# A diffusion block in f32 on one Trainium2 core: 120 of 168 modulation parts computed by DVE during the feed-forward stages

## The chip, the core and the metric

The kernel runs on one core of one Trainium2 chip. Its engines are TensorE (PE in the profile; PEld is its weight load), VectorE (DVE), ScalarE (ACT), GpSimd (POOL) and SyncE (SP, which issues most DMAs); each runs its own instruction list and waits on semaphores. The metric is the device time of one execution in microseconds, the median of several runs. Everything is computed in f32.

## The reference

Two blocks run one after the other over 256 image tokens and 256 context tokens, 1024 channels. The first is a gated-DeltaNet mixer with a pooling mixer. The second has two layers, each of feed-forward, mixer (a short convolution in layer 0, latent attention in layer 1), feed-forward. Ahead of every one of these stages stands a norm whose gain and shift depend on a conditioning vector, and behind it a gate that does too:

```python
def adaln_chunks(cond, w_mod, b_mod):
    m = jax.nn.silu(cond) @ w_mod + b_mod
    return jnp.split(m[:, None, :], N_MOD, axis=-1)      # 9 vectors a layer

def pre(h, g, shift, scale):
    return rms_norm(h, g) * (1 + scale) + shift

def swiglu(h, w1, w3, w2):
    return (jax.nn.silu(h @ w1) * (h @ w3)) @ w2
...
    mx = adaln_chunks(c, w_mod[i], b_mod[i])
    mc = adaln_chunks(c_ctx[None], w_mod[i], b_mod[i])
    h_x = h_x + 0.5 * mx[2] * ffn1(pre(h_x, g_norm[i, 0], mx[0], mx[1]))
    ...
    h_x = h_x + mx[5] * ox                                # the mixer, on mx[3], mx[4]
    h_x = h_x + 0.5 * mx[8] * ffn2(pre(h_x, g_norm[i, 2], mx[6], mx[7]))
```

The change concerns `silu(cond) @ w_mod`: two conditioning rows (c for the image, c_ctx for the context) times modulation matrices of 1024 rows and 3072 columns (first block) and 2 x 9216 columns (second block). Each number of the vectors is a sum over 1024 rows.

## The kernel before

**Stages.** The program goes through: start (the first modulation vectors), the first block's input projection ("in"), its recurrence (eight rounds, L1383 to L1450 on TensorE, about 329 to 617 us of the profile), its output projection ("out", 617 to 709), then feed-forward 0 (from 721), short convolution ("sc", from 1094), feed-forward 1 (from 1281), feed-forward 2 (from 1662), latent attention ("mla", from 2041) and feed-forward 3 (from 2220, image tokens alone). Activations lie with channels on the 128 partitions and up to 512 tokens along the free axis.

**Weights.** All projection weights come as one stream of chunks of 128x1024 (eight tiles of 128x128). SP loads them into `w_raw`, a ring of three (`RING`); ACT writes a rounded high half `w_hi` (L772, `split_ahead`); POOL subtracts it for the low half `w_lo` (L520); TensorE multiplies each tile three times (`product3`: low weight by high input at L544, high by high at L545, high by low at L548) into one of six PSUM banks.

**A feed-forward** runs in two halves (a hardware loop, `Fori`, on each engine). A half has 22 up groups of one chunk (gate and value projection in turn for f = 0 to 10; the first four groups are interleaved, `FFN_FIRST`) and 8 down groups of 11 tiles. For each f, ACT applies SiLU to the gate's bank (L1966), DVE multiplies with the value's bank (`prod`, L2018), ACT rounds that to `g_hi` (L1956), DVE makes `g_lo` (L2009). In DVE's order `low(f-1)` follows `prod(f)`. The down products of tile k need `g_hi` and `g_lo` of f = k. DVE then adds each down group to the residual `h` with the gate (`dve_residual`, L1980) and squares it for the next norm.

**Modulation.** The vectors are made in 11 groups of 2048 columns. A group has 16 parts (the last has 8): a part is 128 rows by 1024 columns, loaded by SP. On TensorE, `mod_part` (L588) takes the silu of the conditioning as weights of 128x32 and runs two matmuls of 512 columns for each part, one on each of two column strips of 32 (a group uses four strips of bank `MOD_BANK`), adding up over eight row blocks k. The trace shows two records for each matmul. When all parts of a group are done, ACT copies the bank (`act_mod_copy`, L614), TensorE transposes it in four matmuls (`mod_turn`, L599), and DVE adds the bias into `mods` (`dve_mod_bias`, L622). Gains and gates of a norm are computed from `mods` by DVE (`dve_gain`, `dve_gate`).

Where the 10 x 16 + 8 = 168 parts stand on TensorE: 16 at the start; 96 in the recurrence, 12 a round, in four blocks (`MOD_SLOTS`: "first" 2, "half" 3, "last" 3, "key" 4; the order is written out by hand, block after block, and the key block ends the round); 56 "late" ones: 21 in the first group of the output stage at its tiles k = 10 to 15 (`LATE_OUT`), and 35 in the norms ahead of sc (9), feed-forward 1 (9), feed-forward 2 (9) and mla (8) (`LATE_TURNS`). Their buffers are `mod_raw` (three), together with `w_raw` a ring of six in the recurrence, and `late`, a ring of nine. SP issues their loads in between the chunks' loads, in one queue.

**Norms.** Between stages TensorE sums DVE's squares (`norm_sum`), DVE and ACT make the reciprocal root, TensorE spreads it over the partitions (`norm_spread`), and for each k DVE scales, ACT writes `n_hi` (L743), DVE `n_lo` (L696).

Of the kernel before, what the change touches and what calls it, by code (L numbers as in the profile page):

```python
# [19 lines left out]
ALU = mybir.AluOpType  # L20
# [69 lines left out]
class Cols:  # L90
# [16 lines left out]
    N = SEL + 15  # L107
# [99 lines left out]
def two_block_kernel(nc, stream, modstream, tokens, ctx2, conds, cols_in, consts_in, rope_tab, count_in, out):  # L207
# [59 lines left out]
    with Scope() as s:  # L267
# [8 lines left out]
        with Scope() as s2:  # L276
            late = s2("late", [P, LATE_RING, CHUNK])
        gb = s("gb", [64, T])
# [78 lines left out]
    mod_used = sem("mod_used")  # L357
    mod_copied = sem("mod_copied")
# [57 lines left out]
    def mod_buffer(p):  # L416

        if p < MOD_EARLY:
            return mod_raw[:, p % 3, :], mod_full[p % 3], 16 * (p // 3 + 1)
        if p < MOD_LATE:  # L420
            n, slot = divmod(p - MOD_EARLY, RECUR_RING)
            room = mod_raw[:, slot, :] if slot < 3 else w_raw[:, slot - 3, :]
            return room, recur_full[slot], 16 * (n + 1)
        n, slot = divmod(p - MOD_LATE, LATE_RING)
        return late[:, slot, :], late_full[slot], 16 * (n + 1)
# [32 lines left out]
    def sp_program(sp):  # L458
# [2199 lines left out]
```

## Time and profile before

| | us |
|---|---|
| three runs | 2431.41, 2426.44, 2426.08 |
| median | 2426.44 |
| the profiled execution, its own time | 2429.39 |
| its span in the trace | 2427.6 |
| TensorE busy | 2303.7 (95%) |
| TensorE's weight loads | 1829.4 (75%) |
| DVE busy | 952.8 (39%) |
| ACT busy | 785.6 (32%) |
| POOL busy | 1027.7 (42%) |
| DMA moved | 297.37 MB, 122 GB/s in the mean |

Busy shares are means over stages that differ: the recurrence is an exchange between TensorE and DVE, the feed-forward stages are long rows of products. So a place is read in the timeline (start and duration in us, engine, instruction; in brackets how long its engine had been idle and what released it) and in the windows, which give for a stretch what each engine was busy, with the granted clock of TensorE (PEclk, 1.00 is 2.4 GHz, 0.50 is 1.2 GHz). In the groups of costly instructions, the last columns say how long the engine stood idle just ahead of them and who ended that.

### The profile page before, as it was taken

How to read it: one execution, taken by the hardware profiler on the slowest of the kernel's cores; microseconds unless marked ns; L12 is line 12 of the kernel's file. 1: busy time of each engine (PE TensorE's matmuls, PEld its weight loads, DVE VectorE, ACT ScalarE, POOL GpSimd, SP SyncE). 2: the span in 40 equal slices, each digit the busy share in tenths (PEclk: the TensorE clock that was granted, in tenths of full speed). 3: DMA queues.
4: the chain of work that ended last, by engine and by line, in shares of the span. 5: the costliest groups of instructions: out<-in, count | busy, mean ns of one | idle time of the engine just before them, and what ended most of it. 6: DMA issues, size and time to landing. Idle time of an engine off the chain costs nothing.

```text
span 2427.6 us, 36791 instructions
## 1 busy us (share of the span) xinstructions
PE 2303.7 (95%) x14268; PEld 1829.4 (75%) x14268; DVE 952.8 (39%) x1611; ACT 785.6 (32%) x1239; POOL 1027.7 (42%) x473
## 2 busy tenths in 40 slices
PE   6998789999879999999999999999999999898999
PEld 2688766767658888887887888887888887547999
DVE  4468646765551131135364121124122114755212
ACT  2443423333323212213223222223222222434443
POOL 0446512323424444443443444443444443304888
PEclk8999879999989999999999999999999999989999
DMA  7334425544543433233432433232433332203655
GB/s 248 91 101 130 148 96 190 178 157 171 216 153 130 130 96 91 90 95 102 150 96 87 165 96 92 91 96 80 164 96 96 96 95 71 76 0 94 184 181 182
DMA packets 82681, 297.37 MB, mean 122 GB/s; under 512 B 9072, under 2 KB 11504, under 8 KB 82288
## 3 DMA queue, kind: packets, MB, share of 16 engines
q1 hardware_dynamic: 82400, 295.03, 37.7%
q8 instruction: 107, 1.75, 0.3%
q10 hardware_dynamic: 144, 0.34, 0.0%
q14 instruction: 30, 0.25, 0.0%
HBM read 294.28 MB, written 1.05 MB: 122 GB/s over the span
## 4 chain that ended last, share of the span: by engine, by line
issue 52%; PE 22%; POOL 19%; DVE 5%; ACT 1%; POOLq 1%; DVEq 0%; ACTq 0%
POOL w_lo L520 19%; PE bank L544 4%; PE bank L548 4%; PE bank L545 4%; PE bank L588 2%; PE bank L1296 1%; PE bank L1307 1%; DVE box L1075 1%; PE bank L919 1%; PE bank L1261 1%; PE bank L1279 0%; PE bank L1252 0%; DVE boxr L1105 0%; DVE boxr L1075 0%; DVE gdn_outer L1646 0%
## 5 line engine op out<-in xcount | busy, mean ns | idle before, releaser
L520 POOL TENSOR_TENSOR w_lo<-w_raw,w_hi 128x1024 fp32r<-128x1024 f32 x383 | 935.4, 2447 | 1175.0 <-ACT w_hi L772 1174.7
L544 PE MATMUL bank<-n_hi,w_lo 128*128 128x512 f32 (+1 forms) x2216 | 799.5, 361 | 31.7 <-POOL w_lo L520 19.5
L548 PE MATMUL bank<-n_lo,w_hi 128*128 128x512 f32 (+1 forms) x2216 | 790.0, 357 | 0.6 <-DVE n_lo L696 0.3
L545 PE MATMUL bank<-n_hi,w_hi 128*128 128x512 f32 (+1 forms) x2216 | 787.3, 355 | 0.0
L772 ACT CAST w_hi<-w_raw 128x1024 fp32r<-128x1024 f32 x383 | 401.2, 1049 | 775.1 <-PE bank L548 768.3
L544 PEld LDWEIGHTS bank<-n_hi,w_lo 128*128 128x128 f32 x2216 | 423.1, 191 | 114.0 <-issue 43.1
L548 PEld LDWEIGHTS bank<-n_lo,w_hi 128*128 128x128 f32 x2216 | 422.7, 191 | 69.0 <-DVE n_lo L696 2.4
L545 PEld LDWEIGHTS bank<-n_hi,w_hi 128*128 128x128 f32 x2216 | 424.8, 192 | 62.6
L2018 DVE TENSOR_TENSOR prod<-silu,bank 128x512 f32<-128x512 f32 (+1 forms) x88 | 54.6, 621 | 727.4 <-PE bank L548 720.1
L544 PE MATMUL bank<-g_hi,w_lo 128*128 128x512 f32 (+1 forms) x768 | 285.2, 371 | 1.1 <-DVE g_lo L2009 1.1
L548 PE MATMUL bank<-g_lo,w_hi 128*128 128x512 f32 (+1 forms) x768 | 283.4, 369 | 0.0
L545 PE MATMUL bank<-g_hi,w_hi 128*128 128x512 f32 (+1 forms) x768 | 282.0, 367 | 0.0
L1980 DVE SCALAR_TENSOR_TENSOR h<-bank,gates,h 128x256 f32<-128x256 f32 x136 | 60.7, 481 | 301.3 <-PE bank L548 301.2
L548 PEld LDWEIGHTS bank<-g_lo,w_hi 128*128 128x128 f32 x768 | 144.0, 188 | 28.2
L544 PEld LDWEIGHTS bank<-g_hi,w_lo 128*128 128x128 f32 x768 | 144.2, 188 | 27.5 <-DVE g_lo L2009 1.5
L545 PEld LDWEIGHTS bank<-g_hi,w_hi 128*128 128x128 f32 x768 | 144.6, 188 | 26.8
L1966 ACT ACTIVATE silu<-bank 128x512 f32<-128x512 f32 (+1 forms) x88 | 47.7, 544 | 287.9 <-PE bank L548 287.9
L1574 POOL TENSOR_TENSOR gdn_t<-gdn_inner,consts 128x256 f32<-128x256 f32 x16 | 13.1, 816 | 177.3 <-DVE gdn_inner L1628 177.3
L1036 DVE SCALAR_TENSOR_TENSOR conv<-bank,cols,conv 128x508 f32<-128x508 f32 (+3 forms) x96 | 63.0, 659 | 60.7 <-ACT conv L976 58.1
L2009 DVE TENSOR_TENSOR g_lo<-prod,g_hi 128x512 fp32r<-128x512 f32 (+1 forms) x88 | 83.1, 946 | 1.7 <-ACT g_hi L1956 1.5
L752 DVE TENSOR_TENSOR nt<-h 128x512 f32<-128x512 f32 (+1 forms) x77 | 78.6, 1021 | 2.6
L588 PE MATMUL bank<-mod_raw,cond 128*32 128x512 f32 x256 | 61.6, 688 | 18.9 <-DMA mod_raw<-in_modstream 18.9
(315 smaller groups left out, 2017.9 us busy)
## 6 DMA issues: line engine op xcount, KB each, us to landing
w_raw<-in_stream SPq DMA_DIRECT2D x383, 512.0 KB, 3.6
mod_raw<-in_modstream SPq DMA_DIRECT2D x64, 512.0 KB, 5.4
late<-in_modstream SPq DMA_DIRECT2D x56, 512.0 KB, 4.6
w_raw<-in_modstream SPq DMA_DIRECT2D x48, 512.0 KB, 5.2
h<-in_tokens SPq DMA_DIRECT2D x1, 2048.0 KB, 10.2
consts<-in_consts SPq DMA_DIRECT2D x1, 1152.0 KB, 10.0
h<-in_ctx SPq DMA_DIRECT2D x1, 1024.0 KB, 7.5
out<-h SPq DMA_DIRECT2D x8, 128.0 KB, 3.4
```

The costliest lines, as they stand in the source:

```text
L520: nc.gpsimd.tensor_tensor(w_lo[:, slot, :], w_raw[:, slot, :], w_hi[:, slot, :].bitcast(F32), ALU.subtract).then_inc(w_lo_ready, 1)
L544: nc.tensor.matmul(out_ap, wl, hi, start=start, stop=False)
L545: nc.tensor.matmul(out_ap, wh, hi, start=False, stop=False)
L548: return nc.tensor.matmul(out_ap, wh, lo, start=False, stop=stop)
L588: last = nc.tensor.matmul(bank[MOD_BANK][32 * j:32 * j + 32, :], cond[:, which, k, :], room[:, jj * 512:(jj + 1) * 512], start=(k == 0), s ...
L752: square = nc.vector.tensor_tensor(nt[:, k % 2, s_], h[:, k, s_], h[:, k, s_], ALU.mult)
L772: nc.scalar.copy(w_hi[:, c % RING, :], w_raw[:, c % RING, :]).then_inc(w_hi_ready, 1)
L1036: ins = nc.vector.scalar_tensor_tensor(acc[:, :, to], src[:, :, of], col(Cols.CONV + ci * CONV + j), acc[:, :, to], ALU.mult, ALU.add)
L1966: nc.scalar.activation(silu[:, f % 2, 0:w], bank[(g0 + g) % BANKS][:, 0:w], ACT.Silu).then_inc(gate_ready, 1)
L1980: last = nc.vector.scalar_tensor_tensor(h[:, d, s_], bank[g % BANKS][:, s_], gates[:, gate, d, c:c + 1], h[:, d, s_], ALU.mult, ALU.add)
L2009: nc.vector.tensor_tensor(g_lo[:, f, 0:w], prod[:, f % 2, 0:w], g_hi[:, f, 0:w].bitcast(F32), ALU.subtract).then_inc(hid_lo, 1)
L2018: nc.vector.tensor_tensor(prod[:, f % 2, 0:w], silu[:, f % 2, 0:w], bank[g % BANKS][:, 0:w], ALU.mult).then_inc(groups_read, 2)
```

## The change

Of the 168 parts 48 stay on TensorE: 16 at the start and four in each round of the recurrence (`MOD_ROUND` 4, "first" 2 and "last" 2; the "half" and "key" blocks are gone, with their copies and turns). The other 120 (groups 3 to 10) are computed by DVE inside feed-forward 0, 1 and 2. None are left in the output stage and in the norms.

For a part, `dve_late` issues two instructions of 128x1024, one for each conditioning row c: the part's rows times the row's number of `cond`, added to `late_acc` (`scalar_tensor_tensor`, L650; for k = 0 a plain product, `tensor_scalar`, L648). `late_acc` so holds sums over k for each of the 128 partitions. At a group's end TensorE adds up the partitions: `late_sum` (L629) multiplies it by selector columns (24 columns more in `Cols`), two matmuls for each of the four strips, into the strip's two rows of `MOD_BANK`; copy, turn and bias follow as before.

`late_plan` gives the places. In feed-forward 0 and 1, "first" (16 parts) is two parts behind each of f = 0 to 7 of half 0; "second" is two behind f = 10, one behind each of the eight down groups, and two behind each of f = 0 to 2 of half 1; "third" is two behind each of f = 5 to 10 of half 1 and two behind each of its first two down groups. Feed-forward 2 has "first" and a "short" group of eight parts (f = 10, and downs 0 to 5, half 0). The sums stand ahead of groups 19 (half 0), 9 and 26 (half 1); in feed-forward 2 ahead of 19 and 5 (half 1). In DVE's order the parts of f stand behind `low(f-1)`, and those of f = 10 ahead of `low(10)`. `late` is a ring of five, `late_acc` exists once: the first part of a group waits for the sum of the group before. The halves of feed-forwards 0 to 2 are written out on TensorE, ACT and DVE instead of looped. SP's queue takes the late parts in between the stream of a feed-forward; the first three chunks of the output stage are loaded early in the recurrence, since `w_raw` no longer serves parts there.

```diff
-MOD_ROUND = 12
-RECUR_RING, LATE_RING = 6, 9
+MOD_ROUND = 4
+RECUR_RING, LATE_RING = 3, 5
...
-LATE_OUT = {10: 4, 11: 4, 12: 4, 13: 4, 14: 3, 15: 2}
-OUT_TURN = 15
-LATE_TURNS = {("sc", 0): (3, 3, 3, None), ("ffn", 1): (2, 0, 7, 8), ("ffn", 2): (5, 4, 0, 9), ("mla", 0): (4, 4, 0, 10)}
+    first = [slot for slot in ups[0:8] for _ in range(2)]
+    second = [ups[10]] * 2 + downs[0:8] + [slot for slot in ups[HALF:HALF + 3] for _ in range(2)]
+    third = [slot for slot in ups[HALF + 5:2 * HALF] for _ in range(2)] + [downs[8]] * 2 + [downs[9]] * 2
+    short = [ups[10]] * 2 + downs[0:6]
...
+    LATE_SUM[n_, 0, 19], LATE_COPY[n_, 0, 20], LATE_TURN[n_, 0, 23], LATE_BIAS[n_, 0, 24] = (g_,) * 4
...
     def load_late(sp, q):
 
+        g, half, k = LATE_ORDER[q]
         if q >= LATE_RING:
-            sp.wait_ge(mod_used, MOD_LATE + q - LATE_RING + 1)
-        load_mod(sp, MOD_LATE + q)
+            sp.wait_ge(late_used, q - LATE_RING + 1)
+        sp.dma_start(late[:, q % LATE_RING, :], modstream[g * MOD_PARTS + 2 * k + half]).then_inc(late_full[q % LATE_RING], 16)
...
+    def late_sum(pe, g):
+
+        pe.wait_ge(late_used, LATE_LAST[g])
+        pe.wait_ge(mod_copied, g)
+        for j in range(4 if g < MOD_GROUPS - 1 else 2):
+            for c in range(2):
+                last = nc.tensor.matmul(bank[MOD_BANK][32 * j:32 * j + 32, :], col(Cols.SEL + 7 - c, 32),
+                                        late_acc[:, c, j, :], start=(c == 0), stop=(c == 1))
+        last.then_inc(late_summed, 1)
...
+    def dve_late(dve, *slot):
+        for g, half, k in LATE_SLOTS.get(slot, ()):
+            q = late_next[0]
             late_next[0] += 1
+            dve.wait_ge(late_full[q % LATE_RING], 16 * (q // LATE_RING + 1))
+            if q:
+                dve.wait_ge(late_used, q)
+            if half == k == 0 and g > LATE_GROUP0:
+                dve.wait_ge(late_summed, g - LATE_GROUP0)
+            part = late[:, q % LATE_RING, :]
+            for c in range(2):
+                acc = late_acc[:, c, 2 * half:2 * half + 2, :].rearrange("p a b -> p (a b)")
+                if k == 0:
+                    last = nc.vector.tensor_scalar(acc, part, cond[:, 1, k, c:c + 1], None, ALU.mult)
+                else:
+                    last = nc.vector.scalar_tensor_tensor(acc, part, cond[:, 1, k, c:c + 1], acc, ALU.mult, ALU.add)
+            last.then_inc(late_used, 1)
...
-    MOD_SLOTS = {"first": 2, "half": 3, "last": 3, "key": 4}
+    MOD_SLOTS = {"first": 2, "last": 2}
...
                 if f:
                     low(f - 1)
+                late(half, 2 * f + 1, "up", f)
             low(HALF - 1)
             for d in range(KT):
                 dve_residual(dve, key, 2 * HALF, gate, w, d, half * MARKS, half * HALF_GROUPS, squares)
+                late(half, 2 * HALF + d, "down", d)
```

On DVE, the end of a first half's up groups in feed-forward 0, and the first residual behind it (`prod` and `g_lo` are the product and the low half of one f, the register instructions count the loop), in the order before:

```order
L2018 TENSOR_TENSOR prod<-silu,bank 128x512
L2009 TENSOR_TENSOR g_lo<-prod,g_hi 128x512
L2014 REGISTER_ALU
L2015 REGISTER_ALU
L2018 TENSOR_TENSOR prod<-silu,bank 128x512
L2009 TENSOR_TENSOR g_lo<-prod,g_hi 128x512 x2
L1978 REGISTER_ALU
L1980 SCALAR_TENSOR_TENSOR h<-bank,gates,h 128x256 x2
```

and now:

```order
L2062 TENSOR_TENSOR prod<-silu,bank 128x512
L2053 TENSOR_TENSOR g_lo<-prod,g_hi 128x512
L2062 TENSOR_TENSOR prod<-silu,bank 128x512
L2053 TENSOR_TENSOR g_lo<-prod,g_hi 128x512
L648 TENSOR_SCALAR late_acc<-late,cond 128x1024 x2
L650 SCALAR_TENSOR_TENSOR late_acc<-late,cond,late_acc 128x1024 x2
L2053 TENSOR_TENSOR g_lo<-prod,g_hi 128x512
L2019 SCALAR_TENSOR_TENSOR h<-bank,gates,h 128x256 x2
```

Four operations of 128x1024, two parts, have come in between the last two low halves; f = 8 and 9 have none.

On TensorE, the first round of the recurrence from the level that the "half" block followed to the one that the "last" block stands in (L1383, L1395, L1400, L1409 and L1419 are the recurrence's own small products, L588 the parts, from buffers `mod_raw` and `w_raw`), before:

```order
L1383 MATMUL bank<-gdn_outer,gdn_at 32x32 x16
L588 MATMUL bank<-mod_raw,cond 32x512 x2
L588 MATMUL bank<-w_raw,cond 32x512 x4
L1395 MATMUL bank<-gdn_t,gdn_outer 32x32 x4
L1400 MATMUL bank<-gdn_outer,gdn_t 32x32 x8
L1395 MATMUL bank<-gdn_t,gdn_outer 32x32 x4
L1400 MATMUL bank<-gdn_outer,gdn_t 32x32 x8
L1409 MATMUL bank<-gdn_outer,gdn_at 64x64 x8
L588 MATMUL bank<-w_raw,cond 32x512 x2
L588 MATMUL bank<-mod_raw,cond 32x512 x4
L1419 MATMUL bank<-gdn_outer,gdn_t 64x64 x8
```

and now:

```order
L1415 MATMUL bank<-gdn_outer,gdn_at 32x32 x16
L1426 MATMUL bank<-gdn_t,gdn_outer 32x32 x4
L1431 MATMUL bank<-gdn_outer,gdn_t 32x32 x8
L1426 MATMUL bank<-gdn_t,gdn_outer 32x32 x4
L1431 MATMUL bank<-gdn_outer,gdn_t 32x32 x8
L1440 MATMUL bank<-gdn_outer,gdn_at 64x64 x8
L608 MATMUL bank<-mod_raw,cond 32x512 x4
L1450 MATMUL bank<-gdn_outer,gdn_t 64x64 x8
```

The six matmuls of the "half" block are gone, and the "last" block has four where it had six.

On TensorE, feed-forward 0, ahead of group 19 of the first half (L564, L565 and L568 are the three products of a tile, L629 the sum), now:

```order
L568 MATMUL bank<-n_lo,w_hi 128x512
L629 MATMUL bank<-late_acc,cols 32x512 x8
L564 MATMUL bank<-n_hi,w_lo 128x512
L565 MATMUL bank<-n_hi,w_hi 128x512
L568 MATMUL bank<-n_lo,w_hi 128x512
```

where products followed on products. All eight matmuls of a sum stand in one row, strip by strip, with the products of group 19 behind them.

## Rows read from the trace of the kernel before

**Rows 1.** The page's busy line: us, share of the span, instructions of each engine.

```profile
PE 2303.7 (95%) x14268; PEld 1829.4 (75%) x14268; DVE 952.8 (39%) x1611; ACT 785.6 (32%) x1239; POOL 1027.7 (42%) x473
```

**Rows 2.** Costliest groups: out<-in xcount | busy, mean ns | idle before, its releaser.

```profile
L520 POOL TENSOR_TENSOR w_lo<-w_raw,w_hi 128x1024 fp32r<-128x1024 f32 x383 | 935.4, 2447 | 1175.0 <-ACT w_hi L772 1174.7
L544 PE MATMUL bank<-g_hi,w_lo 128*128 128x512 f32 (+1 forms) x768 | 285.2, 371 | 1.1 <-DVE g_lo L2009 1.1
```

**Rows 3.** The same view, two groups of DVE in the recurrence.

```profile
L1740 DVE COPY gdn_xt<-bank 64x256 f32<-64x256 f32 x16 | 6.8, 422 | 27.1 <-PE bank L1419 26.9
L1730 DVE COPY gdn_outer<-bank 32x128 f32<-32x128 f32 x16 | 4.6, 286 | 8.1 <-PE bank L1395 7.9
```

**Rows 4.** Timeline, first round of the recurrence, key block: start, us, engine, instruction, [wait, releaser].

```profile
364.80 0.11 PEld L588 LDWEIGHTS bank<-mod_raw,cond 128*32 128x32 f32 x2
364.82 0.12 PEld L588 LDWEIGHTS bank<-mod_raw,cond 128*32 128x32 f32 x2
...
365.25 0.13 PEld L588 LDWEIGHTS bank<-w_raw,cond 128*32 128x32 f32 x4 [0.30 <-issue]
365.26 1.46 PE L588 MATMUL bank<-w_raw,cond 128*32 128x512 f32 x10
...
366.82 0.31 PEld L1296 LDWEIGHTS bank<-gdn_outer,gdn_inner 64*64 64x64 f32 x8 [1.00 <-DVE gdn_inner L1631]
```

**Rows 5.** Timeline of the output stage, TensorE and DVE.

```profile
655.21 1.92 PE L588 MATMUL bank<-late,cond 128*32 128x512 f32 x16
...
675.56 1.05 PE L588 MATMUL bank<-late,cond 128*32 128x512 f32 x4 [1.51 <-DMA late<-in_modstream]
...
685.70 0.26 DVE L622 TENSOR_TENSOR mods<-bank,cols 128x16 f32<-128x16 f32 x2 [16.36 <-PE bank L599]
...
705.70 0.42 DVE L752 TENSOR_TENSOR nt<-h 128x256 f32<-128x256 f32 x1
```

**Rows 6.** Two lines' instructions (ns min/median/max, first to last start); one group.

```profile
L2093 DVE SCALAR_TENSOR_TENSOR sc_conv<-sc_pad,cols,sc_conv x16: 751/754/2781, 1134.2 to 1235.0; 128x512 f32<-128x512 f32 x16
L520 POOL TENSOR_TENSOR w_lo<-w_raw,w_hi x383: 2337/2406/3078, 43.6 to 2425.0; 128x1024 fp32r<-128x1024 f32 x192
L696 DVE SCALAR_TENSOR_TENSOR n_lo<-nt,mods,n_hi 128x256 fp32r<-128x256 f32 x104 | 45.9, 480 | 2.6 <-ACT n_hi L743 2.6
```

**Rows 7.** Timeline, end of the first up stage of feed-forward 0: DVE, GpSimd, TensorE.

```profile
847.50 0.69 DVE L2018 TENSOR_TENSOR prod<-silu,bank 128x512 f32<-128x512 f32 x1 [9.91 <-PE bank L548]
848.11 0.68 DVE L2009 TENSOR_TENSOR g_lo<-prod,g_hi 128x512 fp32r<-128x512 f32 x1
...
849.04 2.56 DVE L2009 TENSOR_TENSOR g_lo<-prod,g_hi 128x512 fp32r<-128x512 f32 x1 [0.26 <-ACT g_hi L1956]
...
848.57 2.48 POOL L520 TENSOR_TENSOR w_lo<-w_raw,w_hi 128x1024 fp32r<-128x1024 f32 x1 [2.19 <-ACT w_hi L772]
...
854.17 2.40 POOL L520 TENSOR_TENSOR w_lo<-w_raw,w_hi 128x1024 fp32r<-128x1024 f32 x1 [3.12 <-ACT w_hi L772]
854.24 0.40 PE L544 MATMUL bank<-g_hi,w_lo 128*128 128x512 f32 x1
```

**Rows 8.** Timeline of the transition into feed-forward 1: TensorE and DVE.

```profile
1286.71 0.79 PE L599 MATMUL bank<-consts,mod_row 128*128 128x128 f32 x4
1287.42 5.14 PE L588 MATMUL bank<-late,cond 128*32 128x512 f32 x28
1288.66 0.88 DVE L696 SCALAR_TENSOR_TENSOR n_lo<-nt,mods,n_hi 128x256 fp32r<-128x256 f32 x2 [0.19 <-ACT n_hi L743]
...
1292.49 0.50 PE L544 MATMUL bank<-n_hi,w_lo 128*128 128x512 f32 x1
```

**Rows 9.** Windows: us, busy PE, PEld, DVE, ACT, POOL, PEclk, DMA share, GB/s.

```profile
618.00:623.27 5.27, 0.00 (x0) 0.03 (x1) 5.09 (x8) 1.30 (x3) 2.77 (x2) 0.83 0.97 371
622.00:628.00 6.00, 4.73 (x22) 4.76 (x23) 2.93 (x5) 0.00 (x0) 0.00 (x0) 0.50 1.03 415
2055.00:2058.00 3.00, 3.00 (x12) 2.58 (x12) 2.93 (x9) 1.48 (x4) 0.00 (x0) 0.52 0.00 0
```

More of the change, by code:

```diff
@@ L1872, in dve_out @@
         out_low(3)
-        for i in range(1, 5):
-            step(dve_gain(dve, i))
-        for i in range(3):
-            step(dve_gate(dve, i))
+        step(dve_gain(dve, 1))
+        step(dve_gate(dve, 0))
         dve.wait_ge(ctx2_in, 16)
@@ L1918, in pe_operands, with halves @@
         return before
+    def halves(eng, n, body):
+        if n == 3:
+            with eng.Fori(0, 2) as half:
+                body(half)
+        else:
+            for half in range(2):
+                body(half)
     def pe_ffn(pe, n):
@@ L1951, in act_ffn, with late, body @@
         g0 = GROUPS_BEFORE[key]
-        act_norm(act, i, m, w, LATE_TURNS.get(("ffn", n), (None,))[-1])
-        with act.Fori(0, 2) as half:
+        act_norm(act, i, m, w)
+        def late(half, g):
+            if n < 3 and (n, half, g) in LATE_COPY:
+                act_mod_copy(act, LATE_COPY[n, half, g])
+        def body(half):
             def high(f):
@@ L1963, in act_ffn @@
                     act.wait_ge(linear_done, half * MARKS + GROUP_DONE[key][g])
+                    late(half, g)
                     if f >= 2:
@@ L1973, in act_ffn @@
                     high(HALF - 1)
+                if j >= 2 * HALF and (j - 2 * HALF) * TILES_PER_CHUNK % HALF < TILES_PER_CHUNK:
+                    late(half, 2 * HALF + (j - 2 * HALF) * TILES_PER_CHUNK // HALF)
+        halves(act, n, body)
     def dve_residual(dve, key, g_first, gate, w, d, mark_off=0, group_off=0, squares=True):
@@ L1991, in dve_ffn, with late, body @@
         dve_norm(dve, i, m, w)
-        if n == 1:
-            dve_mod_bias(dve, 8, turn_bank(key))
-            dve.wait_ge(mod_ready, 9)
-            step(dve_gate(dve, 4))
-            step(dve_gain(dve, 5))
-        if n == 2:
-            dve_mod_bias(dve, 9, turn_bank(key))
-            dve.wait_ge(mod_ready, 10)
-            step(dve_gain(dve, 6))
         squares = n < 3
         steps = SQUARE_STEPS if squares else 0
-        before = dve_count[0]
-        with dve.Fori(0, 2) as half:
-            dve_loop[0] = half * steps
+        def late(half, g, what, at):
+            if n == 3:
+                return
+            if (n, half, g) in LATE_BIAS:
+                dve_mod_bias(dve, LATE_BIAS[n, half, g])
+                if LATE_LAST[LATE_BIAS[n, half, g]] == LATE_ENDS[n]:
+                    dve.wait_ge(mod_ready, LATE_BIAS[n, half, g] + 1)
+                    for which in LATE_USES[n][0]:
+                        step(dve_gain(dve, which))
+                    for which in LATE_USES[n][1]:
+                        step(dve_gate(dve, which))
+            dve_late(dve, n, what, half, at)
+        def body(half):
+            if n == 3:
+                dve_loop[0] = half * steps
             def low(f):
```

177 lines of the change are left out of this document (84 added, 93 removed).

## The prediction

> **What bounds the kernel now.** I read the page's busy line first: TensorE works 95% of the span, DVE 39% and GpSimd 42% [rows 1]. Then the costliest groups: the products of the down stage have 1.1 us of idle time ahead of 285 us of work, while GpSimd's low halves sit idle 1175 us, nearly all of it waiting for ScalarE's high halves, which wait for TensorE [rows 2]. So inside the feed-forward stages TensorE sets the pace, and whatever is put on it there lengthens the span by its whole length. GpSimd starts a low half every 5.60 us [rows 7], which is one chunk of 24 matmuls at 0.233 us. The chain of waits is mostly "issue", no help for costing, so I went stage by stage through the timeline.
>
> Two places are not bound by TensorE alone. In the recurrence TensorE and DVE hand work to each other, and a modulation block costs only as much as the next DVE step waits for it. In the output stage, TensorE waits for loads of late parts and DVE sits idle 16.4 us until the modulation group is turned [rows 5].
>
> **What goes out of the recurrence.** Eight rounds lose their "half" block (3 parts), one of three "last" parts and their "key" block (4 parts). Two parts of one k run on four column strips at once: the 16 records of four parts take from 364.80 to 366.72, 1.92 us, about 0.43 us for each turn of records on a strip [rows 4].
> - Half: behind it DVE's L1730 waits for TensorE 7.9 us in all, over eight rounds [rows 3]; where DVE was late itself, nothing is gained. Gain 8, and no more than that.
> - Last: L1740 waits 26.9 us in all [rows 3], over 3 us a round, so the third part (two turns of records, 0.86 us) is a gain in full: 8 x 0.86 = 7.
> - Key: in the round shown, the next matmul is released by DVE at 366.82, 0.1 us after the block's end, so the block hid under DVE and nothing is gained [rows 4]. Two more rounds read alike; in four the matmul starts right behind the block, and the eighth ends the stage. I take 1.8 for each of those four, 7; the ends are 0 and 8 x 1.92 = 15.
>
> Sum 22, between 10 and 30. GpSimd's work in this stage isn't touched.
>
> **Output stage.** 21 parts and a turn go. Alone, a part takes 1.05 us and waits up to 1.51 us for its load [rows 5]. The stage ends with DVE's residuals and squares, the last of them at 705.7, after the wait that ended at 685.7 [rows 5]. Without the parts, TensorE has the first six groups done at 655.2 + 12 = 667 (655.2 is where the first late block stood), but DVE still has 15 squares of the second block's context to do, now beside GpSimd, which is no longer starved of chunks: it would be ready at about 673 rather than 685.7. It also computes one gain and one gate there instead of four and four. I take 17 of gain; not under 10, and not over 20, which is the whole distance from 685.7 to 705.7.
>
> **Norm transitions.** 35 parts leave the gaps ahead of short convolution, feed-forward 1 and 2, and attention. Where they overran, time comes back: at feed-forward 1 the first normed tile was there by about 1288.6, yet the first product started at 1292.49, behind 5.14 us of parts [rows 8]; 3.9 gained, and I suppose as much at attention. But these parts also kept TensorE at work. After 5.3 us without work its granted clock was 0.50, the lower of the two levels, through the stretch up to 628, and over 5.5 us of products that is 2.8 us lost; another low stretch of 3 us loses 1.5 [rows 9]. Four transitions, each losing 1.5 to 2.8, take back what two gain. I count nothing, between -8 and +8.
>
> So 22 + 17 = 39 us are won.
>
> **What comes in: the sums on TensorE.** At each of eight groups' ends L629 issues 8 matmuls (4 at the last), two records each: 120 records. All in turn would be 120 x 0.43 = 52 us; four strips abreast, as L588 runs, 7 x 1.92 + 1 = 14.4. The order differs: L588 goes round the strips, L629 issues both columns of one strip before the next. In the trace, weights for a strip's second record are loaded at once (364.82) and those for the third only when the second begins (365.25) [rows 4], so I let one record wait per strip: strip after strip starts 0.86 us apart, 3 x 0.86 + 4 x 0.43 = 4.3 us a sum, 2.6 for the short one. 7 x 4.3 + 2.6 = 33 us, all on the path. The eight turns are 0.79 each by the one at 1286.71 [rows 8]: 6 us. The copies (ScalarE) and bias additions (DVE) lie beside products.
>
> The Trainium skill, "TensorE: Matmul & The Clock Gate", section "The mechanism", says that matmuls start and end strictly in program order. By that rule a strip would start only behind the last record of the strip ahead, 3 x 1.29 + 1.72 = 5.6 us a sum and 42 in all. The trace speaks against it: two matmuls, four records, of each part start within 0.04 us across strips [rows 4].
>
> **What comes in: the parts on DVE.** A part is two operations on 128x1024 with two inputs in SBUF. The nearest rows: 0.48 us at 256 columns, 0.754 at 512 [rows 6]; 0.27 more for each 256 gives 1.30 at 1024 (1.51 if simply doubled). The same row reaches 2.781, because an operation with two SBUF inputs stands still while GpSimd works: at 849.04 a 0.68 us operation took 2.56 and ended with GpSimd's low half [rows 6, 7]. GpSimd itself never took over 3.08 against a median of 2.41 [rows 6], so it waits for one DVE operation at most, and DVE is the loser.
>
> A loaded up slot (11.2 us of TensorE, two chunks) then needs from DVE 4 x 1.30 + 0.69 (product, not held up, since one input is PSUM) + 0.68 = 6.6, and 2 x 2.4 of GpSimd's: 11.4, less some GpSimd time under the product. I take S = 11.2 a slot, which is no margin at all; ends 9.6 and 12.2. Three waits follow.
> - The first run of eight slots begins when the four groups done together end, at 22.4 us in the stage, with two slots due at once. DVE ends it at 22.4 + 8 x 11.2 = 112, less 2 for the four single-input operations. TensorE asks for the sum ahead of group 19, at 19 x 5.6 = 106.4. Wait 3.6, three times: 11. At S = 12.2 it is 12; under 10.5, nothing.
> - The next sum, ahead of group 9 of the second half, follows three slots: 22.4 + 33.6 - 0.8 = 55.2 against 50.4. Wait 4.8, twice: 9.
> - The last slot of an up stage. DVE's order puts two parts ahead of the low half that the down stage needs at k = 10. Before, that low half ended at 851.60 and its product started at 854.24 [rows 7]: 2.6 us of cover. Now DVE is free of GpSimd at 851.05, does three operations, is passed by GpSimd at 854.95 (asked at 854.17), ends the fourth at 858.7 and the low half at 859.3. Wait 5, twice (feed-forward 0 and 1, second half); three more have two single-input operations, 0 to 4, say 2. Sum 16.
>
> Ends for the three together: 5 and 75. These seven waits of 3.6 to 5 us leave TensorE idle, and the rows of the clock say that 1.5 to 2.8 us go each time [rows 9]: 7 x 2.1 = 15, between 0 and 20.
>
> SP's queue: a late load waits for the part five before it, and stream loads stand behind it. In a loaded slot that chunk's load runs ahead of its use by the ring of three, two chunks of 5.6 us, so nothing is counted. The written-out halves issue the same products as the loops did; nothing there either. ScalarE's high half waits for DVE's product, and the chunk cast behind it: a lag of DVE beyond some 11 us reaches TensorE that way; it is the same lag as in the first wait and not counted twice.
>
> Sum: 33 + 6 + 16 + 11 + 9 + 15 = 90 us. Net 90 - 39 = +51.
>
> **Rivals.**
> - *DVE stays ahead (other side).* If GpSimd's low halves fall under DVE's other work, S below 10.5, the waits and the clock losses vanish; then 39 us stand against turns and sums. Sums four abreast: 14 + 6 - 39 = -19, 2407 us; it turns at 4.4 us a sum. With sums at 4.3 it comes out even, 2427. For it: DVE is only 39% busy [rows 1]. Against: the 2.56 us row [rows 7].
> - *DVE is slower.* Operations of 1.51 us, S = 12.2: waits of 12 three times, 8 twice, 6 per last slot: 82 with the clock at 20; 33 + 6 + 82 + 20 - 39 = +102, 2528.
> - *Strips strictly in turn.* Sums of 5.6 us, +9, 2487. The Trainium skill's rule above gives it.
> - That the parts aren't moved: the instruction order shows 64 of them gone from the recurrence and 120 on DVE. No chance.
>
> **How the numbers follow.** The sum is made on the profiled span, 2427.6 (page: 2429.39 with what lies around it); the median of runs is 2426.44. 2426.4 + 51 = 2478. Forecast 0.55 (own range 2450 to 2506); DVE ahead 0.18, of which 0.10 faster and 0.08 even; DVE slower 0.17; strips in turn 0.10. A difference of 0.3%, 7 us, is about what a measurement here tells from none. Slower 0.55 + 0.17 + 0.10 = 0.82, some of the lowest part near even, so faster 0.11, same 0.07, slower 0.82. For 8 in 10 the range leaves out the faster case and the top of the slow one: 2425 to 2535.
>
> **What would show it.** L629 at 4.3 us a sum, without gaps, and group lengths of 5.6 otherwise; L650 at 1.3 alone and about 3.5 beside a low half; waits of TensorE on late_acc ahead of groups 19 and 9, and on g_lo in the first down group; the recurrence shorter by about 22, the output stage by 17. Wrong if L650 isn't stretched by GpSimd, if the sums take under 2.5 us, or if the recurrence gives over 30.

## The result

The changed kernel takes 2458.62 us (median of four, 2452.14 to 2467.91) where the kernel before takes 2428.81 (2426.08 to 2431.41): ratio 1.0122, 95% interval 1.0089 to 1.0156, so slower by some 30 us. The direction and the range of the prediction held; the size, 51 forecast, did not, and the terms behind it were wrong in both directions and partly cancelled. The profiled execution took 2455.5 us, its span is 2453.7.

The page of the changed kernel, the lines that answer to [rows 1, 2], and the new operation of DVE (L540, L564, L2053 are L520, L544, L2009 of before):

```profile
PE 2275.7 (93%) x13908; PEld 1832.1 (75%) x13908; DVE 1376.2 (56%) x1851; ACT 774.6 (32%) x1230; POOL 1062.3 (43%) x473
L540 POOL TENSOR_TENSOR w_lo<-w_raw,w_hi 128x1024 fp32r<-128x1024 f32 x383 | 968.7, 2533 | 1171.8 <-ACT w_hi L804 1171.0
L650 DVE SCALAR_TENSOR_TENSOR late_acc<-late,cond,late_acc 128x1024 f32<-128x1024 f32 x210 | 378.1, 1841 | 6.1 <-DVE late_acc L650 0.5
L564 PE MATMUL bank<-g_hi,w_lo 128*128 128x512 f32 (+1 forms) x768 | 288.8, 376 | 20.9 <-DVE g_lo L2053 20.9
```

TensorE has 28 us less to do and the kernel is 26 us longer: the idle time ahead of the down products went from 1.1 to 20.9 us, all of it for `g_lo`. GpSimd's low half grew by 86 ns in the mean; DVE bears the rest of the sharing (L650 takes 1.841 us in the mean, 1.283 in the median).

**A ledger.** All kernels convert the same 383 weight chunks in the same order, so the start of the i-th low half on GpSimd in one trace minus its start in the trace of before says how far the one is ahead or behind there. Where that number changes from one chunk to the next, time was won or lost between them; such a change is called a step below. At the start of (us, minus is ahead of before; e1 to e8 are the experiments):

| stage (chunk) | after | e1 | e6 | e5 | e7 | e8 |
|---|---|---|---|---|---|---|
| the last chunk ahead of the recurrence (53) | -2.4 | -4.6 | -2.3 | -1.6 | -4.1 | -3.6 |
| output stage (54) | -7.4 | +1.6 | +3.5 | -16.2 | -19.0 | -17.2 |
| feed-forward 0 (70) | -22.6 | -13.5 | -11.6 | -32.0 | -34.9 | -33.0 |
| short convolution, past its norm (145) | +1.2 | +1.0 | -1.4 | -17.6 | -27.8 | -28.0 |
| feed-forward 1 (170) | -0.4 | -1.4 | -2.9 | -20.0 | -27.9 | -31.2 |
| feed-forward 2 (236) | +22.3 | +11.9 | +6.3 | -4.5 | -20.6 | -27.1 |
| attention (302) | +28.1 | +12.5 | +7.0 | -3.0 | -19.8 | -26.6 |
| feed-forward 3 (318) | +27.5 | +14.3 | +9.3 | -1.0 | -17.3 | -26.1 |
| the last chunk (382) | +26.1 | +10.9 | +4.7 | -10.2 | -23.2 | -35.4 |

For "after": 5 us are won in the recurrence and 15 in the output stage; feed-forward 0 with the norm behind it loses 24, feed-forward 1 with its norm 23, feed-forward 2 with its norm 6. Inside the feed-forwards the loss comes in steps, from one chunk to the next: 2.1 at each of the eight sums, and 6.7, 7.0, 6.7, 7.0 and 5.6 at the five switches from up to down behind f = 10. Together 17 and 33; the turns and the rest make 3.

**A switch**, in the timeline of the changed kernel (feed-forward 0, first half; DVE, GpSimd, TensorE), and the windows over the wait and behind it (columns as in [rows 9]):

```profile
827.22 0.69 DVE L2062 TENSOR_TENSOR prod<-silu,bank 128x512 f32<-128x512 f32 x1 [9.91 <-PE bank L568]
827.82 0.69 DVE L2053 TENSOR_TENSOR g_lo<-prod,g_hi 128x512 fp32r<-128x512 f32 x1
828.42 3.56 DVE L648 TENSOR_SCALAR late_acc<-late,cond 128x1024 f32<-128x1024 f32 x2
832.09 2.48 DVE L650 SCALAR_TENSOR_TENSOR late_acc<-late,cond,late_acc 128x1024 f32<-128x1024 f32 x2
834.49 2.83 DVE L2053 TENSOR_TENSOR g_lo<-prod,g_hi 128x512 fp32r<-128x512 f32 x1
...
833.84 2.94 POOL L540 TENSOR_TENSOR w_lo<-w_raw,w_hi 128x1024 fp32r<-128x1024 f32 x1 [3.06 <-ACT w_hi L804]
...
837.37 0.79 PE L564 MATMUL bank<-g_hi,w_lo 128*128 128x512 f32 x1 [3.36 <-DVE g_lo L2053]
```

```profile
834.50:838.00 3.50, 0.63 (x2) 0.53 (x3) 2.82 (x2) 0.00 (x0) 2.27 (x1) 0.78 0.26 78
838.00:843.40 5.40, 5.40 (x16) 4.29 (x15) 4.05 (x5) 0.00 (x0) 0.00 (x0) 0.51 0.23 90
```

The low half that [rows 7] showed ended at 851.60, 2.6 us ahead of its use. Here four operations stand ahead of it, GpSimd's chunk gets in before it, and TensorE waits 3.36 us; behind the wait it runs 5.4 us at a granted clock of 0.51, which costs another 2.7 by estimate (half of 5.4). Wait and clock are nearly the whole step of 6.7. At the five switches the waits are 3.36, 4.34, 3.36, 4.34 and 3.35 us, 18.8 together; the rest of the 20.9 stands in feed-forward 3, where nothing was changed and the kernel before has its 1.1. The granted clock in the 5.6 to 6 us behind the five was 0.50, 0.52, 0.50, 0.56 and 0.70.

**A sum**, same trace, ahead of group 19:

```profile
808.08 0.18 PEld L629 LDWEIGHTS bank<-late_acc,cols 128*32 128x32 f32 x8 [0.36 <-issue]
808.08 1.94 PE L629 MATMUL bank<-late_acc,cols 128*32 128x512 f32 x16
808.53 0.15 PEld L629 LDWEIGHTS bank<-late_acc,cols 128*32 128x32 f32 x4 [0.28 <-issue]
808.96 0.15 PEld L629 LDWEIGHTS bank<-late_acc,cols 128*32 128x32 f32 x4 [0.28 <-issue]
```

Eight weights are loaded at once, two on each strip, then four per turn: the strips run abreast from the first record, though the program names them one after the other. 1.94 us, as the 1.92 of four parts [rows 4, 5]. The short sum says the same: it has two strips, loads and runs two records a turn, and takes as long.

```profile
1914.12 1.92 PE L629 MATMUL bank<-late_acc,cols 128*32 128x512 f32 x8
1914.57 0.12 PEld L629 LDWEIGHTS bank<-late_acc,cols 128*32 128x32 f32 x2 [0.31 <-issue]
```

**The recurrence.** After the change, DVE's two groups of [rows 3], and a window over ten microseconds of a round, before and after:

```profile
L1767 DVE COPY gdn_xt<-bank 64x256 f32<-64x256 f32 x16 | 6.8, 422 | 28.7 <-PE bank L1450 28.3
L1758 DVE COPY gdn_outer<-bank 32x128 f32<-32x128 f32 x16 | 4.6, 286 | 0.5
```

```profile
520.00:530.00 10.00, 8.58 (x176) 6.27 (x176) 6.95 (x22) 3.07 (x10) 0.00 (x0) 1.00 0.26 91
520.00:530.00 10.00, 10.00 (x67) 8.10 (x66) 1.93 (x4) 4.02 (x11) 0.00 (x0) 0.54 0.33 107
```

The second wait is gone as forecast (8.1 to 0.5). The first should have shrunk by 7 and grew from 27.1 to 28.7, and the window points at why: a granted clock of 0.54. In the kernel before, the granted clock was 1.00 in each of the 26 stretches of 10 us from 350 to 610; after, it lies below 0.85 in eight of them. That the clock is the cause is shown by e5.

### The profile page after: what moved, and what is told of

It reads as the page before. It is cut to its first block, busy times and chain, and to the rows that moved or that the text cites. A ratio compares the mean times of both kernels' runs of the same rounds, so it can differ in the third digit from the quotient of the medians.

```text
span 2453.7 us, 35367 instructions
## 1 busy us (share of the span) xinstructions
PE 2275.7 (93%) x13908; PEld 1832.1 (75%) x13908; DVE 1376.2 (56%) x1851; ACT 774.6 (32%) x1230; POOL 1062.3 (43%) x473
## 4 chain that ended last, share of the span: by engine, by line
issue 54%; POOL 22%; PE 17%; DVE 6%; ACT 1%; POOLq 1%; DVEq 0%; ACTq 0%
POOL w_lo L540 21%; PE bank L564 3%; PE bank L568 3%; PE bank L565 3%; PE bank L1328 1%; PE bank L1339 1%; DVE box L1107 1%; PE bank L951 1%; PE bank L608 1%; PE bank L1293 1%; PE bank L1311 1%; PE bank L1284 0%; DVE boxr L1137 0%; DVE boxr L1107 0%; DVE gdn_outer L1674 0%
## 5 line engine op out<-in xcount | busy, mean ns | idle before, releaser
L540 POOL TENSOR_TENSOR w_lo<-w_raw,w_hi 128x1024 fp32r<-128x1024 f32 x383 | 968.7, 2533 | 1171.8 <-ACT w_hi L804 1171.0
L564 PE MATMUL bank<-n_hi,w_lo 128*128 128x512 f32 (+1 forms) x2216 | 799.7, 361 | 50.7 <-POOL w_lo L540 19.6
L565 PE MATMUL bank<-n_hi,w_hi 128*128 128x512 f32 (+1 forms) x2216 | 792.2, 357 | 0.0
L568 PE MATMUL bank<-n_lo,w_hi 128*128 128x512 f32 (+1 forms) x2216 | 792.2, 357 | 0.1
L564 PEld LDWEIGHTS bank<-n_hi,w_lo 128*128 128x128 f32 x2216 | 427.9, 193 | 134.1 <-issue 54.6
L568 PEld LDWEIGHTS bank<-n_lo,w_hi 128*128 128x128 f32 x2216 | 426.1, 192 | 66.7 <-DVE n_lo L742 2.3
L565 PEld LDWEIGHTS bank<-n_hi,w_hi 128*128 128x128 f32 x2216 | 428.2, 193 | 63.5
L650 DVE SCALAR_TENSOR_TENSOR late_acc<-late,cond,late_acc 128x1024 f32<-128x1024 f32 x210 | 378.1, 1841 | 6.1 <-DVE late_acc L650 0.5
L564 PE MATMUL bank<-g_hi,w_lo 128*128 128x512 f32 (+1 forms) x768 | 288.8, 376 | 20.9 <-DVE g_lo L2053 20.9
L565 PE MATMUL bank<-g_hi,w_hi 128*128 128x512 f32 (+1 forms) x768 | 286.9, 374 | 0.0
L568 PE MATMUL bank<-g_lo,w_hi 128*128 128x512 f32 (+1 forms) x768 | 286.5, 373 | 0.0
L564 PEld LDWEIGHTS bank<-g_hi,w_lo 128*128 128x128 f32 x768 | 147.2, 192 | 52.6 <-DVE g_lo L2053 23.5
L568 PEld LDWEIGHTS bank<-g_lo,w_hi 128*128 128x128 f32 x768 | 146.6, 191 | 28.0
L565 PEld LDWEIGHTS bank<-g_hi,w_hi 128*128 128x128 f32 x768 | 146.8, 191 | 27.2
L2053 DVE TENSOR_TENSOR g_lo<-prod,g_hi 128x512 fp32r<-128x512 f32 (+1 forms) x88 | 88.7, 1008 | 1.2 <-ACT g_hi L1990 0.9
```

The costliest lines, as they stand in the source:

```text
L540: nc.gpsimd.tensor_tensor(w_lo[:, slot, :], w_raw[:, slot, :], w_hi[:, slot, :].bitcast(F32), ALU.subtract).then_inc(w_lo_ready, 1)
L564: nc.tensor.matmul(out_ap, wl, hi, start=start, stop=False)
L565: nc.tensor.matmul(out_ap, wh, hi, start=False, stop=False)
L568: return nc.tensor.matmul(out_ap, wh, lo, start=False, stop=stop)
L650: last = nc.vector.scalar_tensor_tensor(acc, part, cond[:, 1, k, c:c + 1], acc, ALU.mult, ALU.add)
L2053: nc.vector.tensor_tensor(g_lo[:, f, 0:w], prod[:, f % 2, 0:w], g_hi[:, f, 0:w].bitcast(F32), ALU.subtract).then_inc(hid_lo, 1)
```

## The experiments

Theory at the start: the five switches cost 33 us because of DVE's order; the recurrence lost its gain to TensorE's clock. Rivals: DVE's load itself; an exchange with DVE that doesn't care about the clock.

**e1, the parts of f = 10 behind `low(10)`**

```diff
-                late(half, 2 * f + 1, "up", f)
+                if f < HALF - 1:
+                    late(half, 2 * f + 1, "up", f)
             low(HALF - 1)
+            late(half, 2 * HALF - 1, "up", HALF - 1)
```

> One edit against the changed kernel: in DVE's order the two parts of f = 10 stand behind low(10) instead of ahead of it, in all five places. Theory A (order): what the five switches from up to down cost is the low half standing behind four operations of 128x1024; by the low halves' times the five cost 6.7, 7.0, 6.7, 7.0 and 5.6 us, 33 in all, so 2455.5 - 33 = about 2422 us, and TensorE waits under 0.5 us for g_lo at each. Rival B (load): DVE is too busy around the switch whatever the order, and the delay moves on to the first residuals or the next sums: gain under 10, above 2445 us.

2443.92 us (2440.32 to 2446.59), ratio to before 1.0066 (1.0049 to 1.0083). 15 us won, not 33: theory A's 2422 was missed, and rival B's bound of 2445 too, by one. The five steps are gone, and the waits for `g_lo` fell from 20.9 to 2.2 us, all of which stand in feed-forward 3. Two things stand against it. The sum of the third group, ahead of group 26, waits in feed-forward 0 and 1:

```profile
L564 PE MATMUL bank<-g_hi,w_lo 128*128 128x512 f32 (+1 forms) x768 | 283.4, 369 | 2.2 <-DVE g_lo L2053 2.2
...
1050.43 7.25 DVE L650 SCALAR_TENSOR_TENSOR late_acc<-late,cond,late_acc 128x1024 f32<-128x1024 f32 x4
...
1057.79 3.27 PE L629 MATMUL bank<-late_acc,cols 128*32 128x512 f32 x16 [3.16 <-issue]
```

The last part ends at 1057.68, the sum starts at 1057.79, and its own records run 3.27 us, partly at the low clock: these steps are 6.6 and 6.5 instead of 2.1, together 9 us more. The old delay at the switch had given DVE the time that it now lacks; e6 tries that. And in this profile the output stage starts 9 us later than in that of the changed kernel, though the code ahead of it is the same: the clock fell in more rounds here. So theory A holds for the switches, and B's moved delay is real: it took back 9 of the 33, and the recurrence of this profile another 9.

**e2, one of the two parts ahead, one behind**

```diff
-                late(half, 2 * f + 1, "up", f)
+                if f < HALF - 1:
+                    late(half, 2 * f + 1, "up", f)
+                else:
+                    dve_late_one(half, slice(0, 1))
             low(HALF - 1)
+            dve_late_one(half, slice(1, None))
```

> Of the two parts of f = 10 one stays ahead of low(10), the other stands behind it. Theory A with the clock: half the operations take away 2.5 us or more of the 3.4 us wait, and behind a wait under 1 us the granted clock stays at 1.00, so nearly the whole cost goes: within 5 us of the kernel with both parts behind, about 2425 us. Rival (cost in proportion to the operations ahead of the low half): half of 33 us goes, about 2438 us.

2442.55 us (2438.35 to 2444.97), the same as e1 within 1.4, where a cost in proportion would stand halfway between e1 and the changed kernel, near 2451. (The rival's 2438 was worked out from 33 us, of which e1 gave 15, so that number alone can't tell.) The waits for `g_lo` sum to 2.7 us, and none of them is at a switch. One part fits under the cover of 2.6 us that [rows 7] showed, two don't: the cost here is not a price per operation.

**e3, DVE's parts one column wide**

```diff
+            wide = CHUNK if g == LATE_GROUP0 and k == 0 else 1
-            part = late[:, q % LATE_RING, :]
+            part = late[:, q % LATE_RING, 0:wide]
```

> Every late operation on DVE but those that first write the accumulator is cut to one column; order, loads, waits, sums, copies and turns stay (the late modulation vectors are then not those of the reference). Theory A: outside the five switches DVE's parts cost nothing, so this comes out within 5 us of the kernel with the parts of f = 10 behind, about 2420 us. Rival B (DVE's load, and its sharing with GpSimd, cost TensorE time elsewhere too): 10 us or more below that kernel.

2434.39 us (2421.01 to 2436.65). Against e1 that is 9.5 less, between the two expectations (within 5, or 10 and more): it is what e1 still lost at its two late sums, for here all eight sums are steps of 2.1. With e6, where they are so too, it agrees within 2.4. Step by step too: feed-forward 0 with the norm behind it loses 10.3 here and 10.2 in e6, feed-forward 1 10.5 and 9.2, feed-forward 2 1.5 and 0.8. So away from the switches and the late sums the length of DVE's 378 us of work cost TensorE nothing that these traces show.

**e4, fillers at the end of each round** (on e1)

```diff
+            pe.wait_ge(mod_ready, 1 + sum(at <= r for at, _ in mod_turns))
+            for t in range(2):
+                for j in range(4):
+                    nc.tensor.matmul(bank[MISC_BANK][32 * j:32 * j + 32, :], cond[:, 0, t, :],
+                                     consts[:, 0:4, :].rearrange("p a b -> p (a b)"), start=True, stop=True)
         mod_turn(pe, RECUR_LAST)
```

> The kernel with the parts of f = 10 behind, and at the end of each of the eight rounds of the recurrence eight matmuls of 128x32 by 512 columns into a bank that nobody reads, where the key block of four parts stood before. Theory C (clock): the recurrence gave 7 instead of 22 us because TensorE, with fewer parts, was granted 0.54 to 0.84 of its clock in stretches from 440 us on; with the fillers the clock there is 0.95 or more, the waits of the copy into gdn_xt go from 28 to about 20 us, and the whole gets 5 to 10 us shorter than without them. Rival D (the recurrence is an exchange with DVE, and the clock of TensorE is not what it waits for): no gain, or up to 8 x 1.9 = 15 us longer.

2439.2 us (2437.3 to 2447.3), 4.7 below e1 with the ranges overlapping: little or no gain. The profiled execution is the slowest of the five; in it the wait of the copy into `gdn_xt` stayed at e1's 31.0 and the clock had not come back. (The mean granted clock of an execution is 0.947 to 0.952 in e1, 0.950 to 0.955 here.) The group, and windows of one round that say where the clock is lost (columns as in [rows 9]):

```profile
L1772 DVE COPY gdn_xt<-bank 64x256 f32<-64x256 f32 x16 | 6.8, 422 | 31.0 <-PE bank L1450 30.5
```

```profile
526.00:530.00 4.00, 2.26 (x91) 1.95 (x84) 3.47 (x13) 1.56 (x6) 0.00 (x0) 1.00 0.01 4
530.00:536.00 6.00, 6.00 (x42) 4.44 (x40) 1.37 (x3) 2.25 (x6) 0.00 (x0) 0.55 0.46 173
```

From 526 to 530 TensorE runs 32x32 products with gaps and waits for DVE; then it is granted the low level through the products that DVE waits for. That is the place from which the half block was taken, not the key block. The filler stood in the wrong place, which neither theory had said.

**e5, fillers in the place of the half block** (on e1)

```diff
+            pe.wait_ge(mod_ready, 1 + sum(at < r for at, _ in mod_turns))
+            for j in (0, 1, 2, 3, 0, 1):
+                nc.tensor.matmul(bank[MISC_BANK][32 * j:32 * j + 32, :], cond[:, 0, 0, :],
+                                 consts[:, 0:4, :].rearrange("p a b -> p (a b)"), start=True, stop=True)
             for n, d, t, hs, b0, gc in batches:
                 w = W[d]
                 pe.wait_ge(a_t1, nth(6, r, 4, d))
```

> The kernel with the parts of f = 10 behind, and in each round of the recurrence six matmuls of 128x32 by 512 columns into a bank that nobody reads, where the half block of three parts stood before (the fillers at a round's end, tried first, left the granted clock as low as it was, and the low stretches begin where the half block is missing). Theory C2: it was the half block that kept the clock: granted clock 0.95 or more in every 20 us from 360 to 620, the copy into gdn_xt waits about 20 us instead of 31, the output stage's first low half comes 8 to 16 us earlier than without them, and so does the end: 2428 to 2436 us. Rival D (the clock falls for another reason, and a half block only costs): 0 to 8 us longer, 2444 to 2452.

2418.61 us (2414.79 to 2420.25), ratio to before 0.9962 (0.9949 to 0.9974): 25 us below e1, for 48 matmuls more, and 9 below the range that was expected. The group of DVE that waited longest, and the same ten microseconds as above (the rounds have moved against them, so it is another part of a round):

```profile
L1771 DVE COPY gdn_xt<-bank 64x256 f32<-64x256 f32 x16 | 6.8, 423 | 19.8 <-PE bank L1454 19.5
```

```profile
520.00:530.00 10.00, 10.00 (x119) 8.99 (x110) 5.62 (x13) 7.23 (x21) 0.66 (x1) 1.00 0.32 107
```

From 440 to 600 the granted clock is 1.00 throughout; the 0.95 that was expected everywhere was missed in three stretches of 20 us (0.91 from 380 and from 420, 0.74 from 600). The mean granted clock is 0.959 to 0.965 in all six executions, above each one of e1. The copy into `gdn_xt` waits 7.3 us less than before. From chunk 53 to 54 the kernel gains 14.6 on before; e1 lost 6.2 there. The two kernels differ in the fillers alone, so that difference of 21 is what the held clock gives back, and the fillers' own cost is already paid from it (the wait ahead of `gdn_outer<-bank` is 5.5 again, from 0.5). In feed-forward 3, whose code is untouched, this profile gains 6 us more on before than e1's does; that share stays unexplained (below).

**e6, the third group's sum one down group later** (on e1)

```diff
-        LATE_SUM[n_, 1, 26], LATE_COPY[n_, 1, 27], LATE_TURN[n_, 1, 28], LATE_BIAS[n_, 1, 27] = (g_ + 2,) * 4
+        LATE_SUM[n_, 1, 27], LATE_COPY[n_, 1, 27], LATE_TURN[n_, 1, 28], LATE_BIAS[n_, 1, 27] = (g_ + 2,) * 4
```

> The kernel with the parts of f = 10 behind, and the sum of the third group of feed-forward 0 and 1 ahead of down group 27 of the second half instead of 26, 7.7 us later. Theory: what was left of the cost of the five switches moved to these two sums, which now wait 4.5 us each for DVE (6.6 and 6.5 us from one chunk to the next beside 2.1 at the other sums); a group later they wait no more: 9 us less, about 2435 us, and each of the eight sums costs 2.1 us. Rival (the two sums are dear for another reason, the four bank writes or a low clock): no gain, 2444.

2431.97 us (2431.19 to 2438.14), 12 less than e1 where 9 were expected; every sum is a step of 2.1. In the ledger this kernel loses 11 more than the changed kernel up to the output stage, where the code is the same and the clock fell oftener, and stands 18 better at feed-forward 3: in between, e6's order of DVE and place of the sum are together worth 29 us. So the switches cost 33, of which 9 came back elsewhere until this was mended too.

**e7, 64 parts in the recurrence, 88 on DVE, two groups a feed-forward, none at f = 10**

```diff
-MOD_ROUND = 4
-RECUR_RING, LATE_RING = 3, 5
+MOD_ROUND = 8
+RECUR_RING, LATE_RING = 6, 5
...
-    MOD_SLOTS = {"first": 2, "last": 2}
+    MOD_SLOTS = {"first": 2, "half": 3, "last": 2, "key": 1}
...
+    second = [slot for slot in ups[HALF:HALF + 8] for _ in range(2)]
+    short = second[:KT]
...
+        LATE_SUM[n_, half_, 19], LATE_COPY[n_, half_, 20], LATE_TURN[n_, half_, 23], LATE_BIAS[n_, half_, 24] = (g_,) * 4
```

> 64 parts in the recurrence (first 2, half 3, last 2, key 1 in a round, with the loads of the kernel before), 88 on DVE: two groups in feed-forward 0 and 1, one and a half in feed-forward 2, all behind f = 0 to 7 of a half, none at f = 10, sums ahead of group 19 of each half. From the steps seen so far: recurrence 7 to 10 us shorter than before (third last part, three key parts, clock kept), output stage 15 shorter, six sums and turns 16 to 18 longer, transitions 1 longer: 2428 - 7 = about 2421 us, between 2415 and 2428. Rival (the clock falls in the recurrence with eight parts a round as with four): 2430 or more.

2404.39 us (2397.16 to 2407.72), ratio 0.9896 (0.9871 to 0.9922). Better than expected by 17, and below the range given: the recurrence gains 14.9 (chunk 53 to 54) and not 7 to 10, at a granted clock of 1.00 from 360 to 600 and with the parts that TensorE can hide; feed-forward 3 gives 6, and 4 come ahead of the recurrence, neither of which was expected or is explained.

**e8, fillers in the four norms** (on e7)

```diff
+    def keep_busy():
+        for j in (0, 1, 2, 3, 0, 1):
+            nc.tensor.matmul(bank[MOD_BANK][32 * j:32 * j + 32, :], cond[:, 0, 0, :],
+                             consts[:, 0:4, :].rearrange("p a b -> p (a b)"), start=True, stop=True)
...
             norm_sum(pe, m, width)
+        if busy:
+            keep_busy()
         norm_spread(pe, m, width)
+        if busy:
+            keep_busy()
```

> The kernel with 64 parts in the recurrence, and in the norms ahead of short convolution, feed-forward 1, feed-forward 2 and attention six matmuls of 512 columns, which nobody reads, behind the sum and six behind the spread, where before parts stood. Theory: TensorE's idle time there costs about 2 us each time through a granted clock of 0.50 behind it; with fillers that fit the gaps the first products run at 1.00: 6 to 8 us less than without them. Rival (the fillers overrun and delay the spread and the first products by as much): no gain or up to 4 us more.

2393.92 us (2391.97 to 2394.15), ratio 0.9859 (0.9841 to 0.9876), 10.5 below e7 and 33 below before. In the ledger the stretch from feed-forward 0 to feed-forward 3, with the four norms, is 10.7 shorter than in e7; 6 to 8 were expected. The windows over the norm ahead of short convolution and the products behind it, in the changed kernel and here:

```profile
1092.60:1100.30 7.70, 3.30 (x25) 2.21 (x25) 4.55 (x10) 3.68 (x6) 2.62 (x1) 0.93 0.35 120
1100.30:1106.30 6.00, 5.99 (x15) 4.58 (x16) 5.86 (x15) 3.35 (x8) 0.00 (x0) 0.52 0.00 0
```

```profile
1065.70:1073.40 7.70, 6.85 (x49) 3.26 (x48) 4.52 (x10) 3.65 (x6) 2.64 (x1) 1.00 0.34 122
1073.40:1079.40 6.00, 5.84 (x24) 4.49 (x25) 5.86 (x15) 3.36 (x8) 0.00 (x0) 1.00 0.00 0
```

The norm takes 7.7 us in both, and in e7, so the fillers delay nothing; behind it 15 products fit into 6 us at 0.52, and 24 at 1.00.

## Why the prediction came out as it did

- **Parts out of the recurrence, 22 forecast, 5 measured.** The half block's wait gave 7.6 for 8. With the clock held, e5 gains 14.6: 7.3 in the copy's wait, where the last part was put at 7, and 2.6 that are left of the half block's, since the fillers take 5 of it back; the remaining 5 stand against the key block's 7, which no run shows by itself. The step that failed is that a modulation block "costs only as much as the next DVE step waits for it": the parts also kept TensorE's clock (1.00 before, down to 0.54 after), and I looked for the clock only in the norms and the waits, not in the stage from which most parts went.
- **Output stage, 17 forecast, 15.2 measured**, inside its bounds of 10 and 20. DVE's residuals begin 20 us earlier, 7.5 of it the earlier start of the stage.
- **Norms, 0 forecast, 2 gained.** Feed-forward 1 and attention gain 1.6 and 4.3, short convolution and feed-forward 2 lose 2.2 and 1.3: the overrun comes back and the clock takes from it, as argued; e8 shows what the clock takes in all four together.
- **Sums, 33 forecast, 17 measured.** The mis-sized term is 4.3 us a sum: I let one record wait on each strip before the next strip begins. All four strips start together, 1.94 us, near the lower end that I had put at 14 for all; the short sum, put at 2.6 or 1, costs the same 2.1 as the others, because its two strips have as many turns. The rival "strips strictly in turn" fell with it: the Trainium skill, "TensorE: Matmul & The Clock Gate", section "The mechanism", has matmuls start and end strictly in program order, and the rows of the sum disagree (5.6 us a sum worked out by that rule, 1.94 measured).
- **Turns, 6 forecast**, within the 3 us that are left in the ledger.
- **Waits for the first and second sum, 20 forecast, none measured.** S was put at 11.2 us a slot. The operation was well priced (1.283 us median for 1.30), its stretching was not: four took 7.0 to 7.2 in most loaded slots, so 8.6 us with product and low half, and DVE then stands idle until the next product; 9.3 to 9.4 in eleven of them, 10.7:

```profile
770.36 7.20 DVE L650 SCALAR_TENSOR_TENSOR late_acc<-late,cond,late_acc 128x1024 f32<-128x1024 f32 x4
780.35 0.69 DVE L2062 TENSOR_TENSOR prod<-silu,bank 128x512 f32<-128x512 f32 x1 [2.79 <-PE bank L568]
...
L650 DVE SCALAR_TENSOR_TENSOR late_acc<-late,cond,late_acc x210: 1269/1283/3453, 725.0 to 1875.5; 128x1024 f32<-128x1024 f32 x105
L648 DVE TENSOR_SCALAR late_acc<-late,cond x30: 740/746/2899, 723.5 to 1823.2; 128x1024 f32<-128x1024 f32 x30
```

  I charged two low halves of GpSimd to each slot; 7.20 less 4 x 1.283 is 2.1, so in most slots only one of them held DVE up. Here the rival "DVE stays ahead" was right.
- **The last slot, 16 forecast (two of 5 and three of 2), 33 measured with the clock.** The mechanism was named with its four operations and with GpSimd passing; the waits are 18.8 in all, 3.4 to 4.3 at each of five, and the steps exceed them by 14, most of it the low clock behind them. The two that I put at 5 wait 4.3 us, and the three that I put at 2 wait 3.4, hardly less: I had counted the two single-input operations of these three as free of GpSimd, and the timeline shows two of them taking 3.56, where 2 x 0.746 stand alone.
- **Clock at waits, 15 forecast for seven, about 14 for five.** Near in sum, in other places: five of my seven, the sums, never waited, and three switches that I had not counted did.

The sum by its terms was 90 - 39; in the profile it is 53 - 27. That the net still fell into the range owes to errors of opposite sign, 25 us in all: the sums and the waits ahead of them were 36 too dear, turns and clock 4; the switches were 3 too cheap, and the recurrence's gain 17 too large; the other 5 were won where I had counted nothing (the stages ahead of the recurrence, the norms, feed-forward 3), less 2 in the output stage. That is luck: with the sums and their waits priced as they came, and the rest as forecast, the sum would have been 54 - 39 = 15, 2441 us, below the forecast's own range of 2450 to 2506.

## What to carry to other kernels

Work that hides on the busiest engine is not always free to remove: look at the granted clock in the stage that loses it, and keep it (or fillers) where TensorE would otherwise only run small products while another engine works. Work put on an idle engine costs by its place in that engine's order, so put it behind the operation for which the bound engine waits, and then look at who was late next. Here both, with 32 of the 120 parts put back into the recurrence, turned 30 us of loss into 33 of gain; some 9 of the 33 are feed-forward 3's faster pace, which nobody aimed at.

## What the runs showed of the hardware

- Six matmuls in the right place of a round held the granted clock at 1.00 from 440 to 600 us; eight at its end, in the execution profiled, did not (e5, e4). Where nothing holds it, the same code finds it low in other rounds from one kernel's profile to the next (mostly from 440 us on in the changed kernel, in most rounds from the start in e1), and the four runs of the changed kernel spread over 16 us, those of e8 over 2. What decides in which rounds it falls is not settled here.
- GpSimd holds up even an operation of one column. In e3:

```profile
L651 DVE SCALAR_TENSOR_TENSOR late_acc<-late,cond,late_acc x210: 205/216/2404, 732.3 to 1852.4; 128x1 f32<-128x1 f32 x105
```

  216 ns alone, 2404 at most, the length of a low half. That is the rule of the Trainium skill, "SBUF — State Buffer", section "Who interferes with whom": an operation of DVE with two SBUF inputs and one of GpSimd that reads SBUF exclude each other, and who issued first keeps the port.
- Feed-forward 3 runs at different paces with the same code, at or near full granted clock: four chunks take 11.5 us before, 11.3 in the changed kernel, e1 and e7, 10.9 in e5, e6 and e8 (2.88 to 2.72 a chunk, in the median). It is worth up to 9 us between kernels; no run here was made for it, and it stays open.
